# A hybrid trunk layer on one core: the order of the input projection's tiles, and where the last convolution tile's taps stand

## The chip, the cores and the metric

The kernel runs on one core of a Trainium2 chip. The metric is the device time of one execution of the whole program, in microseconds (us), lower is better; the time before is the median of three runs.

## The reference

One layer of a hybrid network runs on 128 context tokens and 512 latent tokens, all in fp32, with a model width of 1024. Cut to what matters here:

```python
h = rms_norm(x, p['norm1_g']) * (1 + sc1) + sh1
z = h @ p['w_in']                     # 2816 columns
z_shift = z[..., :SHIFT_COLS]         # r, k, v (512 each), then decay and rate LoRA (128)
z_g = z[..., SHIFT_COLS:SHIFT_COLS + LORA_G]      # gate, 128 columns
z_conv = z[..., SHIFT_COLS + LORA_G:]             # 2 x 512 columns
y_rwkv, s_new = rwkv7_bidir(z_shift, z_g, s0, p)  # 8 heads x 64, both directions
y_conv = conformer_conv(z_conv, p)    # u = a * sigmoid(b), depthwise width 31, layer norm, silu
x = x + g1 * (jnp.concatenate([y_rwkv, y_conv], axis=-1) @ p['w_out'])
h = rms_norm(x, p['norm2_g']) * (1 + sc2) + sh2
x = x + g2 * hier_moe(h, p)           # top 2 of 32 experts
```

Each direction of `rwkv7_bidir` shifts r, k and v by one token, forms a decay, a rate and a normalized key per channel, and runs a recurrence over the tokens. The outputs are both normalized token blocks and the final states of the context scan.

## The kernel before, in words

The program writes one instruction stream for each engine; semaphores join them, and each engine executes its own stream in order. It has four stages that follow each other: the front with the input projection, the mixing of tokens (scans), the output projection, and the experts. The change lies in the seam of the first two.

**The projection.** The 2816 columns of z are 22 tiles of 128 columns, listed in their order of computation in `ZTILES` (L234 to L237). For one tile `z_tile` (L510) issues 16 fp32 matmuls of 128x320 on TensorE (PE), 8 for each half of the 640 tokens, into two of four PSUM banks. Two sets of banks alternate, so tile n waits until ScalarE (ACT) and VectorE (DVE) have taken tile n-2: `s_zeva` and `s_zevd`, L515 and L516. `z_taken_by_scalar` (L297) and `z_taken_by_vector` (L394) take it. Of an "rkv" or "lora" tile ACT copies the tokens up to 320 (L322, L323) and DVE the others (L414). A "cb" tile (second half of the convolution's columns) goes through ACT's sigmoid into `uin` (L316); DVE multiplies the "ca" tile of the same channels into it (L408). A "gate" tile is ACT's alone (L308, L309). For the "cb" tile of convolution tile j = 2 or 3 ACT first waits until the taps of tile j-2 are done (L314). The weights come through a ring of five buffers that SyncE (SP) fills (`win_tile`, L256; from tile 10 on in `sp_mix`, L720).

**The taps.** For each of four convolution tiles DVE sums 31 shifted products over 655 columns, one instruction for each tap (L919, L922, L924). SP stores the sums to memory (`cst`, L729).

**The units.** The scans are five units: (direction, two head pairs) four times for the latent tokens, and one for the context. Unit 0 is direction 0 with head pairs 0 and 1, unit 1 direction 0 with pairs 2 and 3. Head pairs 0 and 1 need the rkv tiles 0, 1, 4, 5, 8, 9; pairs 2 and 3 need 2, 3, 6, 7, 10, 11. The preparation of a unit goes: shifts of r, k, v (ACT L811, DVE L950), two LoRA products (PE L1162, ACT L821), squares (ACT L830), a running sum (DVE L958), the norm (PE L1171, DVE L966), logarithm and exponentials on ACT (L839 to L847), `kn` (L973), `kp` (L981 to L984), `ar` (L992 to L995), `bk` (L998 to L1002); then the grams on PE (L1184), which need `ar` and `bk`, and their masking on DVE (L1010); the bonus sums (PE L1171, DVE L1025); turns of two operands (PE L1196, ACT L854 and L856); `mv` (PE L1206, ACT L876); the inversion of the triangular blocks, five groups of small DVE instructions (inv0 to inv4, L1048 to L1059), whose input goes through memory (SP L736, L745) and whose output too (SP L749, L754); then `place` and two merges (PE L1225, L1228, L1231). Then come the unit's eight chained steps X, T, S, Y, which start with the state copy at L1087 and the matmul at L1248.

**The order.** A hand-written table decides the streams. Every event has a place on a line on which unit u begins its chain at u; `PLACES` (L600) gives them for each engine, `Z_PLACES` (L598) the places of the 22 tiles, `ADA_PLACES` (L599) those of the last eight blocks of the modulation projection (PE L492 and L507, DVE L391), and `tap_place` (L639) those of the taps. `order` (L643) sorts the events of one engine by place (DVE and ACT handle tile n 0.05 later than PE computes it). So nothing waits for a clock, but every event waits for all those before it on its engine:

```python
placed += [(Z_PLACES[n] + late, ("z", n, 0)) for n in range(NZ)]
placed += [(tap_place(j, k), ("tap", j, k)) for j in range(4) for k in range(CW)]
```

Of the kernel before, what the change touches and what calls it, by code (L numbers as in the profile page):

```python
# [80 lines left out]
def build(nc, ins, consts, pos, outs):  # L81
    ctx = ExitStack()
    with ctx:
# [148 lines left out]
            return ins["x_prompt"][0] if i == 0 else ins["x_sample"][0, (i - 1) * P:i * P, :]  # L232

        ZTILES = [("lora", 12)]  # L234
        ZTILES += [(n, 14 + j + 4 * (n == "cb")) for j in range(4) for n in ("cb", "ca")]
        ZTILES += [("gate", 13)]
        ZTILES += [("rkv", 4 * m + j) for i in (0, 2) for m in range(3) for j in (i, i + 1)]  # L237
        NZ = len(ZTILES)
        ZDONE = {tile: n + 1 for n, (_, tile) in enumerate(ZTILES)}
        HALF = T // 2  # L240
# [322 lines left out]
        def steps(u):  # L563
            return 2 if u == NU - 1 else 8
# [30 lines left out]
        INVERT = ["inv0", "inv1", "inv2", "inv3", "inv4", "invstore", "place", "merge_y", "merge_z"]  # L595
        CHAIN = ["X", "T", "S", "Y"]
        ENGINES = ("pe", "act", "dve", "sp", "pool")
        Z_PLACES = [-3.2 + 0.1 * n for n in range(16)] + [-1.40, -1.2, -1.0, -0.73, -0.68, -0.62]  # L598
        ADA_PLACES = [-3.2 + 0.1 * n + 0.03 for n in range(8)]  # L599
        PLACES = {  # L600
            "ar": (-0.122, -0.167, -0.029, -0.109, -0.119),
            "bk": (0.131, -0.081, 0.057, -0.107, -0.084),
# [35 lines left out]

        def tap_place(j, k):  # L639

            return -2.93 + 0.25 * j + 0.008 * k

        def order(engine):  # L643

            col = ENGINES.index(engine)
            placed = [(u - 2 + PLACES[ev][col], (ev, u, 0)) for u in range(NU) for ev in EARLY]
            placed += [(u - 1 + PLACES[ev][col], (ev, u, 0)) for u in range(NU) for ev in FILL + INVERT]
            placed += [(u + (i + PLACES[ev][col]) / steps(u), (ev, u, i))
                       for u in range(NU) for i in range(steps(u)) for ev in CHAIN]
            if engine in ("pe", "act", "dve"):  # L650
                late = 0.0 if engine == "pe" else 0.05
                placed += [(Z_PLACES[n] + late, ("z", n, 0)) for n in range(NZ)]
            if engine in ("pe", "act"):
                placed += [(at, ("ada", 4 + n, 0)) for n, at in enumerate(ADA_PLACES)]
            if engine in ("pe", "dve"):
                placed += [(at + 0.09, ("join", 4 + n, 0)) for n, at in enumerate(ADA_PLACES)]
                placed += [(-3.13, ("init", 0, 0))]
            if engine in ("act", "dve"):
                placed += [(-3.145, ("xl", 0, 0))]
            if engine == "sp":  # L660
                placed += [(Z_PLACES[n - NWIN] + 0.01, ("w", n, 0)) for n in range(10, NZ)]
                placed += [(Z_PLACES[n] + 0.07, ("zst", n, 0)) for n in range(NZ) if ZTILES[n][0] == "gate"]
                placed += [(tap_place(j, CW) + 0.01, ("cst", j, 0)) for j in range(4)]
            if engine == "dve":
                placed += [(tap_place(j, k), ("tap", j, k)) for j in range(4) for k in range(CW)]
            return [e for _, e in sorted(placed, key=lambda x: x[0])] + [("final", NU - 1, 0)]
# [11 lines left out]
        for _ev, _u, _ in order("pe"):  # L678
            for _use, _bank in USES.get(_ev, ()):
                FILLED[_u, _use] = len(FILLED) + 1  # L680
                READ[_u, _use] = 1 + sum(BANK[x] == _bank for _, x in READ)
# [35 lines left out]
        def sp_mix():  # L717
            sp = nc.sync
            for ev, u, i in order("sp"):
                if ev == "w":  # L720
                    sp.wait_ge(s_zmm, u - NWIN + 1)
# [51 lines left out]
        def act_mix(chain):  # L773
            act = nc.scalar
            for ev, u, i in order("act"):
                if ev == "z":
                    z_taken_by_scalar(chain, u)
# [1466 lines left out]
```

How the kernel before makes its waits and increments, by code:

```python
    def __call__(self, ins):  # L69
        self.n += 1
        ins.then_inc(self.sem, 1)
        self.eng.wait_ge(self.sem, self.n)
# [1 line left out]
    def announce(self, ins, sem, n):  # L75
        ins.then_inc(sem, 1)
        self.eng.wait_ge(sem, n)
# [164 lines left out]
        def ada_load(m):  # L243
            sp = nc.sync
            if m >= NADA:
                sp.wait_ge(s_adamm, m - NADA + 1)
            sp.dma_start(adaw[:, m % NADA], ins["ada_w"][m]).then_inc(s_adaw[m % NADA], 16)
            if m >= 4:
                if m == 4:
                    sp.wait_ge(s_xT, TILES)
                if m >= 6:
                    sp.wait_ge(s_modblk, m - 5)
                sp.dma_start(adab[0:2, m % 2],
                             ins["ada_b"][0:1, m * 512:(m + 1) * 512].broadcast_to([2, 512])).then_inc(s_adab[m % 2], 16)
# [5 lines left out]
        def sp_front():  # L260
# [11 lines left out]
                sp.dma_start(SL[0:64, a].rearrange("v (h k) -> v h k", h=2),  # L272
                             ins["state_rwkv"][0, 0, a // 4, 2 * (a % 4):2 * (a % 4) + 2].rearrange("h v k -> v h k")
                             ).then_inc(s_sl, 16)
            win_tile(0)
            win_tile(1)
            ada_load(3)
            for m in range(4, 12):
                ada_load(m)
                n = m - 2
                if n >= NWIN:
                    sp.wait_ge(s_zmm, n - NWIN + 1)
                win_tile(n)
# [1 line left out]
        def ada_taken(chain, m):  # L285
            act = nc.scalar
            act.wait_ge(s_adamm, m + 1)
            if m >= 2:
                act.wait_ge(s_modT, m - 1)
```

## Time and profile before

| what | value |
|---|---|
| median of 3 runs | 1381.35 us (1379.21 to 1381.46) |
| profiled execution | 1384.91 us |
| its span in the trace | 1383.1 us |
| mean granted TensorE clock in it | 0.805 |
| PE busy | 1004.3 us, 73% |
| PE weight load busy | 616.2 us, 45% |
| DVE busy | 616.1 us, 45% |
| ACT busy | 303.9 us, 22% |
| POOL busy | 99.3 us, 7% |
| DMA moved | 215.79 MB, mean 156 GB/s |

The profiled execution is 3.6 us above the median of the others, and its span leaves out 1.8 us of it. Start times of rows count from the start of the span. Busy shares are means over the whole span; the stages differ much from each other, so they are read stage by stage. In a timeline row the number in brackets is how long the engine sat idle before the row, and behind the arrow stands what ended that. A matmul in fp32 shows as two records, so a tile of 16 matmuls reads x32.

### The profile page before, as it was taken

The page shows a single profiled execution, that of the slowest core. Times are in us where ns is not written, and L with a number is a line of the kernel's source. Part 1 is how long each engine was busy: PE and PEld are TensorE (multiplying, and loading weights), DVE is VectorE, ACT ScalarE, POOL GpSimd, SP SyncE. Part 2 cuts the span into 40 slices and gives each one's busy share as a digit, 9 for nine tenths or more (in the row PEclk, how much of TensorE's full clock was granted, in tenths as well). Part 3 has the DMA queues.
Part 4 walks back from the last instruction along what each step waited for, and adds up shares of the span by engine and source line. Part 5 has one row for each costly group of instructions (what it writes and reads, how often), then busy time and mean ns, then how long its engine had stood idle before and what let it go on. Part 6 is the DMA issues. An engine that isn't in the chain of part 4 may idle for free. (4 is left out here: it accounts for less than half of the span.)

```text
span 1383.1 us, 15924 instructions
## 1 busy us (share of the span) xinstructions
PE 1004.3 (73%) x6111; PEld 616.2 (45%) x6111; DVE 616.1 (45%) x1276; ACT 303.9 (22%) x517; POOL 99.3 (7%) x82
## 2 busy tenths in 40 slices
PE   1699988985686778768675699605978888788820
PEld 1355555663565646667663345502323333343310
DVE  2318997455666776877424233260111111111125
ACT  2320000416153352732115311001100010011001
POOL 0000000010000101001000000041111111011131
PEclk9799999998665757556577798756999999999975
DMA  9825421110001111011409011145999999665543
GB/s 339 301 105 228 159 78 56 31 23 9 10 22 16 24 16 24 1 17 24 155 12 365 40 46 46 46 185 192 409 419 420 419 415 416 246 235 204 209 140 137
DMA packets 81415, 215.79 MB, mean 156 GB/s; under 512 B 48406, under 2 KB 48784, under 8 KB 64448
## 3 DMA queue, kind: packets, MB, share of 16 engines
q1 hardware_dynamic: 71040, 196.13, 37.7%
q0 software_dynamic: 7520, 10.63, 2.2%
q10 hardware_dynamic: 2783, 8.06, 1.6%
q8 instruction: 47, 0.77, 0.2%
q14 instruction: 25, 0.20, 0.0%
HBM read 206.96 MB, written 22.51 MB: 166 GB/s over the span
## 5 line engine op out<-in xcount | busy, mean ns | idle before, releaser
L522 PE MATMUL bank<-arena 128*128 128x320 f32 x704 | 200.7, 445 | 14.3 <-DVE arena L414 6.1
L522 PEld LDWEIGHTS bank<-arena 128*128 128x128 f32 x704 | 135.3, 194 | 81.4 <-issue 29.9
L1968 PE MATMUL bank<-arena 128*64 128x512 f32 x512 | 128.8, 661 | 29.4 <-DMA arena<-in_expert_w_up 28.4
L922 DVE SCALAR_TENSOR_TENSOR arena<-arena 128x655 f32<-128x655 f32 x116 | 104.6, 902 | 4.6 <-DVE arena L922 0.2
L1968 PEld LDWEIGHTS bank<-arena 128*64 128x64 f32 x512 | 44.3, 152 | 113.1 <-issue 111.7
L1449 PE MATMUL bank<-arena 128*128 128x512 f32 x160 | 78.7, 655 | 11.6 <-issue 11.6
L2049 DVE TENSOR_TENSOR arena<-arena,bank 128x256 f32<-128x256 f32 x16 | 6.7, 422 | 154.7 <-ACT arena L2023 154.7
L1885 PE MATMUL bank<-arena 128*128 128x512 f32 x128 | 61.9, 640 | 12.9 <-DMA arena<-in_expert_w_up 7.2
L1990 PE MATMUL bank<-arena 128*64 128x512 f32 x256 | 60.2, 613 | 9.8 <-DVE arena L2052 9.8
L884 ACT ACTIVATE arena<-bank 64x128 f32<-64x128 f32 (+1 forms) x68 | 19.9, 292 | 171.6 <-PE bank L1257 170.3
L1449 PEld LDWEIGHTS bank<-arena 128*128 128x128 f32 x160 | 33.4, 212 | 54.2 <-issue 54.2
L1248 PE MATMUL bank<-arena 64*64 64x64 f32 x320 | 24.5, 291 | 43.4 <-DVE arena L1107 35.7
L1135 POOL TENSOR_TENSOR arena<-arena 128x2048 f32<-128x2048 f32 x5 | 18.0, 3609 | 437.6 <-PE bank L1184 437.6
L1257 PE MATMUL bank<-arena 64*64 64x64 f32 x320 | 37.0, 284 | 14.4 <-DVE arena L1091 14.4
L1954 PE MATMUL bank<-arena 128*128 128x128 f32 x128 | 19.3, 296 | 36.6 <-DMA arena<-tokens_for_experts,arena 36.6
L1885 PEld LDWEIGHTS bank<-arena 128*128 128x128 f32 x128 | 25.5, 204 | 44.2 <-issue 39.9
L1257 PEld LDWEIGHTS bank<-arena 64*64 64x64 f32 x320 | 31.2, 189 | 27.6 <-DVE arena L1091 17.2
L1059 DVE TENSOR_TENSOR arena<-arena 128x56 f32<-128x56 f32 (+22 forms) x155 | 40.7, 263 | 5.3
L1057 DVE TENSOR_TENSOR arena<-arena 128x56 f32<-128x56 f32 (+22 forms) x155 | 40.5, 261 | 5.3
L1248 PEld LDWEIGHTS bank<-arena 64*64 64x64 f32 x320 | 18.6, 188 | 47.6 <-DVE arena L1107 38.7
L1954 PEld LDWEIGHTS bank<-arena 128*128 128x128 f32 x128 | 16.1, 195 | 49.1 <-issue 49.1
L1225 PE MATMUL bank<-arena 32*32 32x32 f32 x320 | 18.1, 236 | 26.5 <-ACT arena L863 26.5
(287 smaller groups left out, 1527.4 us busy)
## 6 DMA issues: line engine op xcount, KB each, us to landing
arena<-in_expert_w_gate SPq DMA_DIRECT2D x40, 1024.0 KB, 16.3
arena<-in_expert_w_up SPq DMA_DIRECT2D x40, 1024.0 KB, 22.3
arena<-in_expert_w_down SPq DMA_DIRECT2D x40, 1024.0 KB, 20.3
arena<-in_ada_w SPq DMA_DIRECT2D x12, 2048.0 KB, 10.2
arena<-in_w_in SPq DMA_DIRECT2D x22, 512.0 KB, 3.6
arena<-expert_rows SPq DMA_DIRECT2D x10, 512.0 KB, 8.4
arena<-in_x_sample SPq DMA_DIRECT2D x8, 512.0 KB, 7.6
arena<-in_w_out SPq DMA_DIRECT2D x1, 4096.0 KB, 14.8
```

Of the source, the lines that this page charges most:

```text
L522: mm = nc.tensor.matmul(psum[4 + 2 * (n % 2) + half][:, 0:HALF], wring[:, n % NWIN, k], hT[:, k, half * HALF:(half + 1) * HALF], start=(k ...
L884: ins_ = nc.scalar.activation(SAV[b][0:64, i::steps(u), C * h:C * h + C], psum[6 + h][0:64, 0:n * C].rearrange("p (n c) -> p n c", c=C), A ...
L922: chain(nc.vector.scalar_tensor_tensor(acc, src, w, acc, ALU.mult, ALU.add))
L1057: chain(nc.vector.tensor_tensor(tmp, UL[:, 0:t, t:t + 1].broadcast_to(w), WI[:, t:t + 1, j0:16].broadcast_to(w), ALU.mult))
L1059: ins_ = nc.vector.tensor_tensor(WI[:, 0:t, j0:16], WI[:, 0:t, j0:16], tmp, ALU.add)
L1248: mm = nc.tensor.matmul(psum[6 + h][0:64, k * C:(k + 1) * C], AR[b][r, gc_, 0:C], ST[r, i % 2, k, :], start=True, stop=True)
L1257: mm = nc.tensor.matmul(psum[6 + h][0:64, k * C:(k + 1) * C], GM[b][0:64, GC * h + gc_, 0:C], XS[0:64, at:at + C], start=True, stop=True)
L1449: mm = nc.tensor.matmul(psum[2 * (i % 2) + n][:, :], lhs, wout[:, c, n * 512:(n + 1) * 512], start=(c == 0), stop=(c == 7))
L1885: mm = nc.tensor.matmul(psum[2 + s][:, :], xeT[:, s, c], gu[:, :, c, :], start=(c == 0), stop=(c == KD - 1))
L1954: mm = nc.tensor.transpose(psum[c // 4][:, (c % 4) * P:(c % 4 + 1) * P], xe[:, n % NG, c::KD], ident)
L1968: mm = nc.tensor.matmul(psum[2 + n % 2][r, :], xeT[:, n % 2, c, r], gu[:, :, c, :], start=(c == 0), stop=(c == KD - 1))
L1990: mm = nc.tensor.matmul(psum[5 + h][r, :], hidT[:, n % 2, c, r], wd[:, c, h * 512:(h + 1) * 512], start=(c == 0), stop=(c == 1))
```

## The change

It changes the order of the 22 tiles, and the places of tiles, modulation blocks and taps:

- **Order of the tiles.** Before: lora, the eight tiles of convolution tiles 0 to 3 (cb, then ca, of each), gate, rkv of head pairs 0 and 1, rkv of pairs 2 and 3. Now: lora, the six of convolution tiles 0 to 2, rkv of pairs 0 and 1 (n = 7 to 12), the two of convolution tile 3 (n = 13, 14), gate (n = 15), rkv of pairs 2 and 3 (n = 16 to 21).
- **Places of the tiles and blocks.** All begin 0.3 later, which alone moves nothing against each other; of the last ones the places relative to unit 0's preparation change.
- **Places of the taps.** The 31 taps of convolution tile 3 get places from -1.3 on, steps of 0.012: among unit 0's preparation.

```diff
--- before.py
+++ after.py
@@ -232,9 +232,10 @@
             return ins["x_prompt"][0] if i == 0 else ins["x_sample"][0, (i - 1) * P:i * P, :]
 
         ZTILES = [("lora", 12)]
-        ZTILES += [(n, 14 + j + 4 * (n == "cb")) for j in range(4) for n in ("cb", "ca")]
-        ZTILES += [("gate", 13)]
-        ZTILES += [("rkv", 4 * m + j) for i in (0, 2) for m in range(3) for j in (i, i + 1)]
+        ZTILES += [(n, 14 + j + 4 * (n == "cb")) for j in range(3) for n in ("cb", "ca")]
+        ZTILES += [("rkv", 4 * m + j) for m in range(3) for j in (0, 1)]
+        ZTILES += [("cb", 21), ("ca", 17), ("gate", 13)]
+        ZTILES += [("rkv", 4 * m + j) for m in range(3) for j in (2, 3)]
         NZ = len(ZTILES)
         ZDONE = {tile: n + 1 for n, (_, tile) in enumerate(ZTILES)}
         HALF = T // 2
@@ -595,8 +596,8 @@
         INVERT = ["inv0", "inv1", "inv2", "inv3", "inv4", "invstore", "place", "merge_y", "merge_z"]
         CHAIN = ["X", "T", "S", "Y"]
         ENGINES = ("pe", "act", "dve", "sp", "pool")
-        Z_PLACES = [-3.2 + 0.1 * n for n in range(16)] + [-1.40, -1.2, -1.0, -0.73, -0.68, -0.62]
-        ADA_PLACES = [-3.2 + 0.1 * n + 0.03 for n in range(8)]
+        Z_PLACES = [-2.9 + 0.1 * n for n in range(13)] + [-1.5, -1.38, -1.2, -1.0, -0.74, -0.70, -0.68, -0.63, -0.58]
+        ADA_PLACES = [-2.9 + 0.1 * n + 0.03 for n in range(8)]
         PLACES = {
             "ar": (-0.122, -0.167, -0.029, -0.109, -0.119),
             "bk": (0.131, -0.081, 0.057, -0.107, -0.084),
@@ -638,7 +639,7 @@
 
         def tap_place(j, k):
 
-            return -2.93 + 0.25 * j + 0.008 * k
+            return -2.63 + 0.26 * j + 0.008 * k if j < 3 else -1.3 + 0.012 * k
 
         def order(engine):
 
@@ -654,9 +655,9 @@
                 placed += [(at, ("ada", 4 + n, 0)) for n, at in enumerate(ADA_PLACES)]
             if engine in ("pe", "dve"):
                 placed += [(at + 0.09, ("join", 4 + n, 0)) for n, at in enumerate(ADA_PLACES)]
-                placed += [(-3.13, ("init", 0, 0))]
+                placed += [(-2.83, ("init", 0, 0))]
             if engine in ("act", "dve"):
-                placed += [(-3.145, ("xl", 0, 0))]
+                placed += [(-2.845, ("xl", 0, 0))]
             if engine == "sp":
                 placed += [(Z_PLACES[n - NWIN] + 0.01, ("w", n, 0)) for n in range(10, NZ)]
                 placed += [(Z_PLACES[n] + 0.07, ("zst", n, 0)) for n in range(NZ) if ZTILES[n][0] == "gate"]
```

**On DVE, at the start of unit 0's preparation** (L922 and L923 taps, L414 and L415 copies of rkv tiles, L950 and L951 shifts, L409 the multiplications of a "ca" tile, L958 and L959 the running sum). Before:

```order
L922 SCALAR_TENSOR_TENSOR arena<-arena 128x655
L924 SCALAR_TENSOR_TENSOR arena<-arena 128x655
L414 COPY arena<-bank 128x320 x3
L950 SCALAR_TENSOR_TENSOR arena<-arena 128x512 x6
L414 COPY arena<-bank 128x320
L958 SCALAR_TENSOR_TENSOR arena<-arena 128x512 x2
L966 TENSOR_SCALAR arena<-bank 128x512 x2
L973 SCALAR_TENSOR_TENSOR arena<-arena 128x512 x2
L414 COPY arena<-bank 128x320
```

Now:

```order
L925 SCALAR_TENSOR_TENSOR arena<-arena 128x655
L415 COPY arena<-bank 128x320 x3
L951 SCALAR_TENSOR_TENSOR arena<-arena 128x512 x6
L409 TENSOR_TENSOR arena<-arena,bank 128x128
L409 TENSOR_TENSOR arena<-arena,bank 128x192
L409 TENSOR_TENSOR arena<-arena,bank 128x320
L959 SCALAR_TENSOR_TENSOR arena<-arena 128x512 x2
L967 TENSOR_SCALAR arena<-bank 128x512 x2
L920 TENSOR_SCALAR arena<-arena 128x655
L923 SCALAR_TENSOR_TENSOR arena<-arena 128x655 x6
L974 SCALAR_TENSOR_TENSOR arena<-arena 128x512 x2
L923 SCALAR_TENSOR_TENSOR arena<-arena 128x655 x9
```

The last taps are no longer ahead of the shifts; behind the six shifts stand the three multiplications of the "ca" tile of convolution tile 3, then running sum, norm, and the taps in pieces between `kn`, `kp`, `ar` and `bk`.

**On PE, from the grams of unit 0 on** (L1184 and L1185 the grams, L522 and L523 projection tiles of 16, L1171 and L1172 the bonus sums, L1196 and L1197 the two turns, L1206 and L1207 `mv`). Before:

```order
L522 MATMUL bank<-arena 128x320 x32
L1184 MATMUL bank<-arena 128x128 x32
L522 MATMUL bank<-arena 128x320 x16
L1171 MATMUL bank<-arena 128x512 x2
L522 MATMUL bank<-arena 128x320 x16
L1196 MATMUL bank<-arena 128x128 x16
L522 MATMUL bank<-arena 128x320 x16
L1196 MATMUL bank<-arena 128x128 x16
L1206 MATMUL bank<-arena 64x64 x32
L1162 MATMUL bank<-arena 128x512 x4
```

Now:

```order
L523 MATMUL bank<-arena 128x320 x32
L1185 MATMUL bank<-arena 128x128 x32
L523 MATMUL bank<-arena 128x320 x32
L1172 MATMUL bank<-arena 128x512 x2
L523 MATMUL bank<-arena 128x320 x16
L1197 MATMUL bank<-arena 128x128 x16
L523 MATMUL bank<-arena 128x320 x16
L1197 MATMUL bank<-arena 128x128 x16
L523 MATMUL bank<-arena 128x320 x16
L1207 MATMUL bank<-arena 64x64 x32
L1163 MATMUL bank<-arena 128x512 x4
```

Behind the grams stand five projection tiles instead of three; two are ahead of the bonus sums instead of one, and the last is behind the second turn and ahead of `mv`.

**On DVE, from the masking of the grams to the inversion** (L1010 and L1011 masking, L1025 and L1026 bonus, L1048 to L1057 and L1049 to L1058 the inversion's start). Before:

```order
L1010 TENSOR_TENSOR arena<-bank,arena 128x512 x8
L1025 TENSOR_TENSOR arena<-bank,arena 128x512 x2
L1048 MEMSET arena 128x512
L1050 MEMSET arena 64x16 x2
L1057 TENSOR_TENSOR arena<-arena 128x31
```

Now:

```order
L1011 TENSOR_TENSOR arena<-bank,arena 128x512 x8
L1026 TENSOR_TENSOR arena<-bank,arena 128x512 x2
L415 COPY arena<-bank 128x320
L1049 MEMSET arena 128x512
L1051 MEMSET arena 64x16 x2
L1058 TENSOR_TENSOR arena<-arena 128x31
```

A copy of a projection tile (n = 17) now stands between bonus and inversion.

## Rows read from the trace of the kernel before

**Rows 1.** Stretches: start:end, length, busy us (count) of PE, PEld, DVE, ACT, POOL, clock, DMA.
```profile
170.00:248.00 78.00, 65.83 (x229) 44.18 (x230) 60.59 (x73) 5.49 (x18) 0.52 (x1) 0.96 0.21 65
...
364.00:738.00 374.00, 277.45 (x3128) 227.39 (x3128) 244.84 (x630) 135.18 (x238) 14.44 (x4) 0.64 0.15 37
```
**Rows 2.** Timeline of DVE, 180 to 283 us: start, us, line, tiles, shapes, [idle before].
```profile
180.31 1.20 DVE L408 TENSOR_TENSOR arena<-arena,bank 128x128 f32<-128x128 f32 x3
181.55 18.82 DVE L922 SCALAR_TENSOR_TENSOR arena<-arena 128x655 f32<-128x655 f32 x20
200.40 0.90 DVE L924 SCALAR_TENSOR_TENSOR arena<-arena 128x655 f32<-128x655 f32 x1
...
238.89 0.49 DVE L414 COPY arena<-bank 128x320 f32<-128x320 f32 x1 [6.70 <-PE bank L522]
247.51 0.49 DVE L414 COPY arena<-bank 128x320 f32<-128x320 f32 x1 [8.12 <-PE bank L522]
249.54 4.70 DVE L950 SCALAR_TENSOR_TENSOR arena<-arena 128x512 f32<-128x512 f32 x6 [1.55 <-ACT arena L811]
...
258.77 2.49 DVE L958 TENSOR_TENSOR_SCAN arena<-arena 128x512 f32<-128x512 f32 x2
...
269.80 1.54 DVE L973 SCALAR_TENSOR_TENSOR arena<-arena 128x512 f32<-128x512 f32 x2 [7.09 <-ACT arena L847]
...
275.59 1.23 DVE L992 SCALAR_TENSOR_TENSOR arena<-arena 128x1024 f32<-128x1024 f32 x1
...
281.38 1.54 DVE L1002 SCALAR_TENSOR_TENSOR arena<-arena 128x512 f32<-128x512 f32 x2
```
**Rows 3.** Timeline of PE, 190 to 340 us, same columns.
```profile
193.90 10.54 PE L522 MATMUL bank<-arena 128*128 128x320 f32 x32 [3.39 <-DVEq L400]
...
229.94 17.46 PE L522 MATMUL bank<-arena 128*128 128x320 f32 x64 [1.23 <-DVE arena L414]
247.33 1.99 PE L1162 MATMUL bank<-arena 64*128 64x512 f32 x8
...
281.44 6.59 PE L1184 MATMUL bank<-arena 64*128 64x128 f32 x64 [4.36 <-issue]
...
296.68 1.88 PE L1171 MATMUL bank<-arena 128*128 128x512 f32 x4
...
317.37 1.91 PE L1196 MATMUL bank<-arena 128*128 128x128 f32 x16
320.73 3.91 PE L1206 MATMUL bank<-arena 64*64 64x64 f32 x64 [1.45 <-ACT arena L856]
...
334.31 3.78 PE L1171 MATMUL bank<-arena 128*128 128x512 f32 x4 [5.78 <-ACT arena L830]
```
**Rows 4.** Timeline of DVE, 297 to 364 us.
```profile
298.67 0.69 DVE L1025 TENSOR_TENSOR arena<-bank,arena 128x512 f32<-128x512 f32 x1 [0.17 <-PE bank L1171]
...
307.28 0.49 DVE L414 COPY arena<-bank 128x320 f32<-128x320 f32 x1 [3.70 <-PE bank L522]
...
317.64 0.49 DVE L414 COPY arena<-bank 128x320 f32<-128x320 f32 x1 [2.16 <-PE bank L522]
322.61 3.12 DVE L950 SCALAR_TENSOR_TENSOR arena<-arena 128x512 f32<-128x512 f32 x4 [4.47 <-ACT arena L811]
...
336.49 0.69 DVE L966 TENSOR_SCALAR arena<-bank 128x512 f32<-128x512 f32 x1 [2.25 <-PE bank L1171]
...
342.25 0.18 DVE L1059 TENSOR_TENSOR arena<-arena 128x16 f32<-128x16 f32 x1
...
363.83 0.23 DVE L1087 COPY arena<-arena 128x128 f32<-128x128 f32 x1
```
**Rows 5.** Timeline of ACT, 328 to 333 us.
```profile
328.60 1.28 ACT L821 ACT_TABLE_LOAD   x1
329.89 2.85 ACT L821 ACTIVATE arena<-bank,arena 128x512 f32<-128x512 f32 x4
```
**Rows 6.** Timeline of PE, the projection's first tile.
```profile
65.64 11.89 PE L522 MATMUL bank<-arena 128*128 128x320 f32 x32 [2.14 <-ACT arena L373]
```

## The prediction

> **What bounds the kernel now.** I read the stretches first, then the timelines of DVE, PE and ACT around the seam, each row's bracket before its busy time. From 364 to 738 us the scans run: PE is busy 277 of 374 us at a granted clock of 0.64, DVE 245 [rows 1]. The chain X, T, S, Y goes round between engines there, and its order is the same in both programs. It starts with the state copy at 363.83 [rows 4]. Everything behind it follows it, up to the end; so the question is when that copy starts.
>
> Before it, three stretches have different limits. (1) Up to 201.3 us DVE sets the pace: from 180.31 to 201.3 it has no gap [rows 2], and PE waits 3.39 us before a tile because DVE's place for an earlier tile stands behind taps [rows 3]. From 170 to 248 us DVE is busy 60.6 of 78 us [rows 1]. (2) From 231 to 281 us DVE waits: 6.70 and 8.12 us for tiles, 1.55 for a shift, 7.09 for ACT's exponentials [rows 2]. That is the room for the taps. PE meanwhile computes tiles that nobody needs yet, and waits only 4.36 us before the grams at 281.44 [rows 3]. (3) Behind the grams PE is full up to 317.37 and beyond, with three tiles between its other work [rows 3], and DVE, which has to invert the blocks, waits for those tiles' copies: 3.70 and 2.16 us, then 4.47 for ACT's shift [rows 4]. So the seam is bound by DVE first, by the preparation's own latency in the middle, by PE at the end.
>
> **The change part by part.** No instruction on DVE or PE is added or removed; the count of ACT's table loads stays the same too. What counts is the order.
>
> *Up to the last tap of convolution tile 2.* DVE ended it at 201.30 [rows 2]. Now the multiplications of a "ca" tile (181.55 - 180.31 = 1.24 us) are not ahead of it, but the copies of three rkv tiles are (0.52 each, the 0.49 of the row and its gap): +0.3, so 201.6. The next copy ends at 202.1, and PE may start tile 12. PE's idle time before tile 11, about 3 us, takes the place of the 3.39 us; that tile again runs partly at the lower clock (10.54 us for one, where two take 17.46 at full clock [rows 3]), but still ends before 202.1.
>
> *PE up to tile 14.* A tile takes (247.33 - 229.94) / 2 = 8.70 us, the LoRA products 1.9 [rows 3]. Tile 12 starts at 202.1, tile 13 at 210.8, LoRA at 219.5, tile 14 at 221.4, and it ends at 230.2. The shifts start from tile 12: before, from copy 247.51 to the sixth shift's end 254.24 were 6.7 us [rows 2]; now they end at 217.7, **37 us earlier**.
>
> *The new wait on DVE.* Behind the shifts stand the multiplications of tile 14. DVE waits for it from 217.7 to 230.2: **12.5 us idle**. Queued behind are running sum, norm, all the taps of convolution tile 3. This is a good part of the room that the change wanted to fill.
>
> *From there to the grams.* Multiplications 1.24; running sum and norm 3.94 (from 258.77 to 262.71, where the wait of 7.09 begins [rows 2]): 235.4. ACT's norm and exponentials take 7.09: `kn` starts at 242.5, and the first seven taps (0.65 + 6 x 0.94 = 6.3) lie inside that wait. A tap is (200.40 - 181.55) / 20 = 0.94. From `kn` to the third instruction of `bk` were 281.38 - 269.80 = 11.6 us with two tile copies; now one copy, 11.1, and 23 taps between, 21.7. `bk` is ready at 275.3, PE's grams start at 275.4 instead of 281.44: **6.0 us earlier** [rows 2, 3]. PE has finished tiles 15 and 16 by 249.3 and waits 26 us for them, while five tiles instead of three are still to be computed.
>
> *Behind the grams.* Grams 6.5 (281.9), tiles 17 and 18 17.4 (299.3), then the bonus sums: 296.68 before [rows 3], 2.6 us later now. DVE ended the bonus 2.68 us after that start, at 299.36 [rows 4]: now 302.0. The copy of tile 17 stands behind it (302.5), and tile 19 needs its banks: PE, free at 301.1, waits 1.5 us. Tile 19 302.6 to 311.3, turn 1.75, tile 20 to 321.8, turn, tile 21 to **332.2**; before, the last tile ended at 317.37. `mv` starts at 332.2 instead of 320.73 [rows 3].
>
> *DVE.* inv1 and inv2 took from 307.80 to 315.48, 7.7 us, behind a tile's copy [rows 4]; now from 311.9 to 319.6. Then it waits for tiles 20 and 21: the last copy ends at 332.8, two shifts of unit 1 3.15 (335.9), inv3, shift of v and running sum 8.5 (325.76 to 334.24) to 344.4. The norm needs ACT: `mv`'s copies end 0.6 behind PE's (336.7), shift of v 1.5, sigmoids 2.85, squares 1.5: 342.6; PE's norm starts at 342.7, DVE's 2.18 later as before (334.31 to 336.49 [rows 3, 4]), at 344.9. From there to inv4's end were 342.43 - 336.49 = 5.9: 350.8 instead of 342.43, **8.4 later**. What follows (inverse through memory, place, merges) is the same in both, 21.4 us [rows 4]: state copy at 372.2.
>
> *ACT's table load.* The gate's sigmoid now comes behind the exponentials and loads its table at 242.4, while ACT has nothing to do; the load of 1.28 us at 328.60 falls away, since the table is there [rows 5]. In the sum it is left out; with it the squares would end at 343.9, and the end would be 1.3 us later. The Trainium skill (ScalarE: Activation LUTs, What ACT_TABLE_LOAD costs) puts a switch at about 2.66 us with its drain; the row has the next activation 0.01 us behind the load, and I go by the row.
>
> *SP, POOL and the rest at nothing.* SP issues the weights of tiles 13 to 21 behind the end of the tile five before, and PE runs 25 us behind it. The store of convolution tile 3 now stands ahead of the store of the grams; its tap ends at 277.8, before the masking does. The scale on POOL follows the grams. The inversion's input is back from memory before the bonus ends, as before. If one of these covers went, it would cost a few us.
>
> **The sum**: 8.4 us later, 1384.9 + 8.4 = 1393.3 for the profiled execution. That stands 3.6 above the median of the runs shown, so the forecast against it is 1381.35 + 8.4, **1389.8 us**, slower by 0.6%.
>
> **Rivals.**
> *The lead of the grams is kept.* If the inversion alone decided the state copy, the 6.0 us would go through: 1381.4 - 6.0 = 1375.4, faster. For it: the inversion is a DVE chain, and DVE still has gaps behind the grams. Against it: those gaps are waits for tiles, which stand ahead of inv1 and inv3 in DVE's order. It decides only if the grams start before 275.4 - 8.4 = 267.0, that is, if two thirds of the wait of 12.5 us aren't there. Chance 0.05.
> *The two cancel*: half of that wait, or less delay behind `mv`, leaves 1381 within 0.2% (2.8 us, about what a measurement can tell from no change). Chance 0.07.
> *The lower clock bites PE's queue.* PE is idle for 26 us before the grams. When it came from a pause before the first tile, that tile took 11.89 us instead of 8.8 [rows 6], 3.1 more at half the clock (1.2 of 2.4 GHz). The grams also followed a pause before (4.36 us), so some of it is in their 6.59 us and in the sum; a tile behind them at the low level, and another after the waits for ACT, would add 1.7 to 5: 1391.5 to 1395. Chance 0.18. The Trainium skill (TensorE: Matmul & The Clock Gate, HAM oscillation) warns of just such idle gaps, after which PE restarts cold; by that rule the order is bad for PE, which is behind it.
> *The change doesn't do what it says*, no taps under the preparation: the streams show that they are there; 0.01, with the middle case.
>
> The forecast itself, 1387 to 1391.5, has 0.69. So faster by over 0.2%: 0.05; within 0.2%: 0.08; slower: 0.87. The range from 1385.0 to 1394.0 takes in the forecast's own and most of the clock case.
>
> **What would show it.** Right: shifts of unit 0 end near 218 and DVE then waits some 12 us on the "ca" multiplications; grams near 275 with about 26 us of PE idle before; last tile's copy on DVE near 332; state copy near 372; no table load before the sigmoids of unit 1. Wrong: grams before 267, or a state copy before 364; then the queue of tiles behind the grams was not what held the inversion, or DVE did not wait for tile 14. From the state copy to the end the two traces should differ by less than 3 us; if not, something in the scans moved that I hold fixed.

## The result and the profile after

The changed kernel takes **1390.53 us** (median, 1389.46 to 1391.15), the kernel before 1380.37 on the same chip (1377.37 to 1385.19). The ratio is 1.0068, with a 95% interval from 1.0053 to 1.0084: slower by 0.7%. The profiled execution took 1390.63 us, 1388.8 of it in the span, at a mean granted clock of 0.801.

The two stretches that the change turns round, in the view of stretches of the changed kernel:

```profile
202.00:248.00 46.00, 46.00 (x170) 30.87 (x168) 22.04 (x28) 18.94 (x26) 0.00 (x0) 1.00 0.20 60
248.00:275.00 27.00, 0.78 (x6) 0.48 (x6) 25.89 (x29) 0.61 (x2) 0.00 (x0) 0.57 0.09 32
```

PE runs without a gap for 46 us and then does next to nothing for 27, in which DVE is full. The timeline of DVE there (lines count one more than before; L409 multiplies a "ca" tile, L951 shifts, L959 is the running sum, L923 a tap, L1003 the last of `bk`, L1026 the bonus):

```profile
200.55 1.02 DVE L415 COPY arena<-bank 128x320 f32<-128x320 f32 x2
210.14 0.49 DVE L415 COPY arena<-bank 128x320 f32<-128x320 f32 x1 [8.58 <-PE bank L523]
212.19 4.81 DVE L951 SCALAR_TENSOR_TENSOR arena<-arena 128x512 f32<-128x512 f32 x6 [1.55 <-ACT arena L812]
229.48 1.20 DVE L409 TENSOR_TENSOR arena<-arena,bank 128x128 f32<-128x128 f32 x3 [12.49 <-PE bank L523]
230.72 2.49 DVE L959 TENSOR_TENSOR_SCAN arena<-arena 128x512 f32<-128x512 f32 x2
...
241.75 1.54 DVE L974 SCALAR_TENSOR_TENSOR arena<-arena 128x512 f32<-128x512 f32 x2 [0.81 <-ACT arena L848]
243.32 8.52 DVE L923 SCALAR_TENSOR_TENSOR arena<-arena 128x655 f32<-128x655 f32 x9
...
274.49 1.54 DVE L1003 SCALAR_TENSOR_TENSOR arena<-arena 128x512 f32<-128x512 f32 x2
...
299.57 0.69 DVE L1026 TENSOR_TENSOR arena<-bank,arena 128x512 f32<-128x512 f32 x1 [16.73 <-PE bank L1172]
...
310.76 0.49 DVE L415 COPY arena<-bank 128x320 f32<-128x320 f32 x1 [4.89 <-PE bank L523]
...
331.48 0.49 DVE L415 COPY arena<-bank 128x320 f32<-128x320 f32 x1 [9.87 <-PE bank L523]
...
371.45 0.23 DVE L1088 COPY arena<-arena 128x128 f32<-128x128 f32 x1
```

The shifts end at 217.00, against 254.24 before [rows 2], and the new wait of 12.49 us for tile 14 stands behind them. The wait of 7.09 for ACT [rows 2] is down to 0.81, filled by seven taps. The timeline of PE:

```profile
220.51 8.88 PE L523 MATMUL bank<-arena 128*128 128x320 f32 x32
...
230.94 17.39 PE L523 MATMUL bank<-arena 128*128 128x320 f32 x64
274.55 3.79 PE L1185 MATMUL bank<-arena 64*128 64x128 f32 x32 [26.22 <-issue]
278.57 2.62 PE L1185 MATMUL bank<-arena 64*128 64x128 f32 x32 [0.23 <-DVE arena L1011]
281.11 17.49 PE L523 MATMUL bank<-arena 128*128 128x320 f32 x64
298.44 1.88 PE L1172 MATMUL bank<-arena 128*128 128x512 f32 x4
301.80 8.85 PE L523 MATMUL bank<-arena 128*128 128x320 f32 x32 [1.47 <-DVE arena L415]
...
322.60 8.78 PE L523 MATMUL bank<-arena 128*128 128x320 f32 x32
331.31 3.94 PE L1207 MATMUL bank<-arena 64*64 64x64 f32 x64
```

The grams start at 274.55 instead of 281.44 [rows 3], behind 26.22 us in which PE had nothing to do. Then five tiles stand between them and `mv`, where three did. The timeline of ACT shows the moved table load, and that none is left ahead of unit 1's sigmoids (compare [rows 5]):

```profile
241.66 1.28 ACT L309 ACT_TABLE_LOAD   x1
...
337.49 2.85 ACT L822 ACTIVATE arena<-bank,arena 128x512 f32<-128x512 f32 x4
```

**Where the time went**, between the two profiled executions. Grams 6.9 us earlier (281.44 to 274.55). From the grams to the last tile's copy on DVE 56.9 us instead of 36.2 (317.64 - 281.44 [rows 3, 4]): 20.7 more, which are two tiles (17.4), the second turn that now stands ahead of the last tile (1.75) and the wait of 1.47. From that copy to the state copy 40.0 us instead of 46.2 (363.83 - 317.64 [rows 4]): 6.2 less. Sum 7.6 later. The last tile now stands behind the second turn of operands instead of ahead of it, so ACT's shift is done when the tile comes (4.47 us of DVE's wait go, [rows 4]). DVE's wait ahead of the norm falls from 2.25 [rows 4] to 0.42, with the table load of 1.28 gone from ACT's work ahead of it. The two waits together are 6.3 us, and so the 6.2:

```profile
344.09 0.69 DVE L967 TENSOR_SCALAR arena<-bank 128x512 f32<-128x512 f32 x1 [0.42 <-PE bank L1172]
```

The front runs up to 3 us earlier or later from one profiled execution to the next (the second tile starts at 77.05 in the earliest of the ten, e4, and at 79.95 in the latest, before). So I count from the start of the second tile on PE (79.95 in the profile of before, 79.02 in that of after) to the state copy: 283.88 before, 292.43 after, **8.55 us later**. From the state copy to the end of the span are 1019.3 and 1017.4 us.

### The profile page after: what moved, and what is told of

Same layout as the page of the kernel before. It is cut to its first block and busy times, and to the rows that moved or that the text cites. A ratio compares the mean times of both kernels' runs of the same rounds, so it can differ in the third digit from the quotient of the medians.

```text
span 1388.8 us, 15922 instructions
## 1 busy us (share of the span) xinstructions
PE 996.0 (72%) x6111; PEld 613.4 (44%) x6111; DVE 616.4 (44%) x1276; ACT 303.9 (22%) x517; POOL 99.0 (7%) x82
## 5 line engine op out<-in xcount | busy, mean ns | idle before, releaser
L523 PE MATMUL bank<-arena 128*128 128x320 f32 x704 | 198.6, 441 | 7.5 <-DVE arena L415 5.4
L523 PEld LDWEIGHTS bank<-arena 128*128 128x128 f32 x704 | 134.3, 193 | 73.2 <-issue 20.9
L1969 PE MATMUL bank<-arena 128*64 128x512 f32 x512 | 125.7, 647 | 31.1 <-DMA arena<-in_expert_w_up 30.2
L923 DVE SCALAR_TENSOR_TENSOR arena<-arena 128x655 f32<-128x655 f32 x116 | 104.7, 902 | 4.5 <-DVE arena L923 0.2
L1450 PE MATMUL bank<-arena 128*128 128x512 f32 x160 | 78.7, 655 | 11.6 <-issue 11.6
L1991 PE MATMUL bank<-arena 128*64 128x512 f32 x256 | 58.5, 599 | 9.4 <-DVE arena L2053 9.4
L1450 PEld LDWEIGHTS bank<-arena 128*128 128x128 f32 x160 | 33.4, 212 | 54.2 <-issue 54.2
L1185 PE MATMUL bank<-arena 64*128 64x128 f32 x320 | 29.9, 341 | 30.2 <-issue 26.2
L1886 PEld LDWEIGHTS bank<-arena 128*128 128x128 f32 x128 | 25.4, 204 | 44.3 <-issue 40.0
L1058 DVE TENSOR_TENSOR arena<-arena 128x56 f32<-128x56 f32 (+22 forms) x155 | 40.6, 262 | 5.3
L1185 PEld LDWEIGHTS bank<-arena 64*128 64x128 f32 x320 | 26.1, 242 | 33.0 <-issue 32.1
```

The lines of the kernel that those rows point to most:

```text
L523: mm = nc.tensor.matmul(psum[4 + 2 * (n % 2) + half][:, 0:HALF], wring[:, n % NWIN, k], hT[:, k, half * HALF:(half + 1) * HALF], start=(k ...
L923: chain(nc.vector.scalar_tensor_tensor(acc, src, w, acc, ALU.mult, ALU.add))
L1058: chain(nc.vector.tensor_tensor(tmp, UL[:, 0:t, t:t + 1].broadcast_to(w), WI[:, t:t + 1, j0:16].broadcast_to(w), ALU.mult))
L1185: mm = nc.tensor.matmul(psum[BANK[f"g{q + h}"]][:, n * P:(n + 1) * P], BK[r, gc_, :], AR[b][r, gc_, :], start=True, stop=True)
L1450: mm = nc.tensor.matmul(psum[2 * (i % 2) + n][:, :], lhs, wout[:, c, n * 512:(n + 1) * 512], start=(c == 0), stop=(c == 7))
L1886: mm = nc.tensor.matmul(psum[2 + s][:, :], xeT[:, s, c], gu[:, :, c, :], start=(c == 0), stop=(c == KD - 1))
```

## The experiments

All in one table. "Seam" is that distance, second tile on PE to state copy, less the 283.88 of before; "medians" is the kernel's median less the one of before on its chip. Line numbers in the rows of an experiment lie higher by the lines that its edit inserts.

| kernel | seam, us | medians, us | median, us | ratio to before (95%) |
|---|---|---|---|---|
| the change | +8.55 | +10.2 | 1390.53 | 1.0068 (1.0053 to 1.0084) |
| e1_taps_alone | +13.49 | +16.0 | 1396.37 | 1.0116 (1.0094 to 1.0137) |
| e2_two_tiles_ahead | -8.25 | -7.3 | 1373.00 | 0.9950 (0.9931 to 0.9968) |
| e3_bonus_first | +7.97 | +10.0 | 1390.30 | 1.0068 (1.0047 to 1.0088) |
| e4_mult_later | +5.80 | +5.7 | 1386.08 | 1.0051 (1.0028 to 1.0074) |
| e5_inversion_first | +5.13 | +5.9 | 1386.62 | 1.0045 (1.0028 to 1.0062) |
| e6_split_taps | -19.50 | -18.9 | 1361.86 | 0.9859 (0.9828 to 0.9889) |
| e7_before_again | +0.04 | | 1383.40, one run | |
| e8_combined | -21.50 | -21.0 | 1359.73 | 0.9834 (0.9802 to 0.9866) |

In all eight kernels with a median the two columns agree within 2.6 us. To within that it carries the prediction's first claim: what the seam does, the kernel does.

**e1_taps_alone.** The order of tiles of before, and only the taps of convolution tile 3 moved:

```diff
-            return -2.93 + 0.25 * j + 0.008 * k
+            return -2.93 + 0.25 * j + 0.008 * k if j < 3 else -1.3 + 0.012 * k
```

> The order of the tiles, and all places but those of the last taps, are those of before; only the 31 taps of convolution tile 3 get the change's places among unit 0's preparation. My theory (what counts is when the grams start and how many tiles PE still has behind them): shifts end near 246 us (8 earlier than 254.2), but running sum and norm follow tile 16 as before, and 23 taps and two copies lie between kn and bk: kn near 260, bk and grams near 293.5 instead of 281.4, with the same three tiles behind. State copy near 376 instead of 363.8, time 12 us above before (1392 to 1394), so slower than the change. Rival (DVE's waits are free room, taps in them cost nothing and leave the stretch ahead of the shifts shorter): state copy 8 us earlier than before, time near 1372.

Measured: 1396.37 us, state copy at 376.61. The timelines of PE (first four rows) and of DVE in this kernel:

```profile
250.49 17.39 PE L522 MATMUL bank<-arena 128*128 128x320 f32 x64
293.80 3.79 PE L1184 MATMUL bank<-arena 64*128 64x128 f32 x32 [25.92 <-issue]
297.81 2.97 PE L1184 MATMUL bank<-arena 64*128 64x128 f32 x32 [0.22 <-DVE arena L1010]
300.70 8.88 PE L522 MATMUL bank<-arena 128*128 128x320 f32 x32
```
```profile
238.30 0.49 DVE L414 COPY arena<-bank 128x320 f32<-128x320 f32 x1 [8.12 <-PE bank L522]
240.34 4.70 DVE L950 SCALAR_TENSOR_TENSOR arena<-arena 128x512 f32<-128x512 f32 x6 [1.55 <-ACT arena L811]
...
295.30 0.90 DVE L924 SCALAR_TENSOR_TENSOR arena<-arena 128x655 f32<-128x655 f32 x1
```

With the tiles where they were, the shifts come only 9.2 us earlier (240.34 against 249.54 [rows 2]), and 21.7 us of taps (23 of them; seven lie in ACT's wait, the last behind `bk`) stand between them and `bk`: the grams come 12.4 later. From the grams to the last copy are 36.6 us (36.2 before), from there to the state copy 46.2, as before. So the taps in the preparation cost by themselves. Of the 37 us by which the change brings the shifts forward they give 9.2; the other 28 come with the tile order, which also puts two more tiles behind the grams. The tile order can't be run with the taps where they were, since the taps of convolution tile 3 need tile 14, which the new order puts behind the first pairs.

**e2_two_tiles_ahead.** The changed kernel with three of the six tiles of pairs 2 and 3 in PE's pause instead of one (the gate is there in both), so three behind the grams, as in the kernel before:

```diff
-        ... + [-1.5, -1.38, -1.2, -1.0, -0.74, -0.70, -0.68, -0.63, -0.58]
+        ... + [-1.5, -1.38, -1.2, -1.12, -1.06, -0.98, -0.68, -0.63, -0.58]
```

> The change, with tiles 16, 17 and 18 placed earlier on all engines, so that PE computes 17 and 18 in its pause before the grams and has three tiles behind them, as before. My theory: grams start near 275 to 276 (two copies of 0.5 more ahead of them), the last tile ends near 313 to 315, state copy near 358 (363.8 less the 6 us lead of the grams), 13 to 14 us below the change: 1376 to 1378, and 4 to 6 below the kernel before. Rival (the taps between kn, ar and bk are what costs, and the tiles behind the grams are hidden): the grams do not start earlier than in the change, so nothing is gained, 1390. Rival on the clock (a pause of 26 us before the grams costs PE its speed behind it): filling the pause gains at most the 1 to 3 us by which grams and tiles 17 and 18 ran slower.

Measured: 1373.00 us, faster than both kernels. PE in this kernel:

```profile
247.40 8.85 PE L523 MATMUL bank<-arena 128*128 128x320 f32 x32 [0.78 <-ACT arena L324]
258.23 8.85 PE L523 MATMUL bank<-arena 128*128 128x320 f32 x32 [1.98 <-DVE arena L415]
273.35 3.79 PE L1185 MATMUL bank<-arena 64*128 64x128 f32 x32 [6.26 <-issue]
```

Counted from the second tile the grams start where they do in the changed kernel (196.0 us behind it, 195.5 there), so what is gained lies behind them: the last copy comes 39.6 us behind the grams instead of 56.9, the state copy 40.0 behind it (352.96), as in the changed kernel. The direction was expected, but the state copy came about 5 us earlier than I had written. 1.7 of them are the front's, whose second tile started that much earlier. For the rest, the expectation had from the grams to the state copy the 82.4 us of before, and they are 79.6: 3.4 more up to the last copy, with one turn and waits for the masking more ahead of it, and 6.2 less behind it. The two tiles are the whole slowdown and more.

**e3_bonus_first.** The changed kernel with the bonus sums on PE directly behind the grams:

```diff
+        MOVED = {('pe', 'bonus', 0): -0.745}
...
+            placed = [(MOVED.get((engine, *e[:2]), at), e) for at, e in placed]
```

> The change, with PE's bonus sums of unit 0 ahead of tile 17 instead of behind tile 18. DVE's bonus then comes near 284 instead of 300, and the inversion starts near 292 instead of 301.8. My theory (the last tile's end on PE holds what follows): only the wait of 1.5 us before tile 19 goes, state copy 1 to 1.5 us earlier, time 1389 to 1390. Rival (the inversion's start decides): state copy 10 us earlier, time near 1380.

Measured: 1390.30 us. PE (first row) and DVE in this kernel:

```profile
282.35 1.96 PE L1175 MATMUL bank<-arena 128*128 128x512 f32 x4 [1.08 <-DVE arena L1014]
```
```profile
283.56 0.69 DVE L1029 TENSOR_TENSOR arena<-bank,arena 128x512 f32<-128x512 f32 x1 [0.62 <-PE bank L1175]
...
293.69 0.48 DVE L1052 MEMSET arena<- 128x512 f32 x1 [0.17 <-DVE arena L415]
```

The inversion starts 8.1 us earlier (293.69; in the changed kernel at 301.83), the seam is 0.6 us shorter. Expected were 1 to 1.5: the wait of 1.47 before tile 19 is gone, but PE now waits 1.08 for the masking, ahead of the bonus sums. The wait of 16.73 on DVE, the longest of the seam, costs next to nothing, and that the inversion starts late doesn't either.

**e4_mult_later.** The changed kernel with the multiplications of tile 14 on DVE behind the running sum instead of ahead of it:

```diff
+        MOVED = {('dve', 'z', 14): -1.307}
```

> The change, with DVE's three multiplications of tile 14 moved from ahead of the running sum to behind it. The running sum (2.5 us) then lies inside the wait of 12.5 us. My theory (that wait is at the head of one chain up to the grams, and every microsecond there goes through the tiles behind them to the state copy): grams 2.5 us earlier (272), state copy 2.5 earlier (369), time 2 to 3 below the change, 1387.5 to 1388.5. Rival (PE's queue or ACT alone decides, DVE ahead of the grams does not): no difference, 1390.5.

Measured: 1386.08 us. DVE in this kernel:

```profile
218.59 2.49 DVE L962 TENSOR_TENSOR_SCAN arena<-arena 128x512 f32<-128x512 f32 x2 [3.60 <-ACT arena L825]
227.47 1.20 DVE L409 TENSOR_TENSOR arena<-arena,bank 128x128 f32<-128x128 f32 x3 [6.40 <-PE bank L523]
```

The seam is 2.75 us shorter, little more than the running sum of 2.49 that now lies inside the wait for tile 14. The median is 4.4 below that of the changed kernel (each less before on its chip), where 2 to 3 were expected; the single runs reach from 1384.25 to 1392.62. The state copy follows the grams one for one: 4.55 earlier in this profile than in that of the change at the grams (270.00), 4.72 at the state copy (366.73).

**e5_inversion_first.** The changed kernel with inv3 and inv4 on DVE ahead of the last tile's copy:

```diff
+        MOVED = {('dve', 'inv3', 0): -0.612,
+                 ('dve', 'inv4', 0): -0.611}
```

> The changed kernel with the third and fourth step of the inversion on DVE ahead of the last tile's copy (places -0.612 and -0.611 instead of behind it). Theory (the last tile's end on PE sets the state copy through the norm and ACT's exponentials; the inversion itself is late by little): DVE has 9.87 us of idle time ahead of the last copy, so the copy stays near 331.5; the inverse is then back from memory before ACT has ended unit 1's exponentials (353.5), and ACT's placing of it can start at 353.5 instead of 356.95. State copy 3.4 earlier, near 368; time 1387.1, 3.4 below the changed kernel. Rival (the inversion alone, held up by the copies of tiles, sets the state copy): its last steps end near 332 instead of 349.9, and the state copy comes 10 or more earlier, 1380 or less. Second rival (the inversion hides behind the exponentials in any case): no change, 1390.5.

Measured: 1386.62 us, state copy at 368.51. ACT in this kernel:

```profile
352.92 1.06 ACT L852 ACTIVATE arena<-arena 128x1024 f32<-128x1024 f32 x1
354.01 2.62 ACT L868 ACTIVATE arena<-arena 32x1024 f32<-32x1024 f32 x2
```

ACT places the inverse directly behind unit 1's exponentials; in the changed kernel it waits 3.46 us for the transfer. The seam is 3.4 shorter, which is the theory's number. The inversion was on the path, but only by that; the exponentials of unit 1, which go by the last tile, stand right behind.

**e6_split_taps.** e2 and e4 together, and the last 14 of the 31 taps put behind the grams (seven end up behind the masking, seven behind the bonus; 13 of them stood ahead of `bk`, the last one behind it already):

```diff
-            ... else -1.3 + 0.012 * k
+            ... else -1.3 + 0.012 * k if k < 17 else -0.83 + 0.004 * k
```

> Two tiles ahead of the grams, as in e2, the multiplications of tile 14 behind the running sum, as in e4, and 14 of the 31 taps of convolution tile 3 taken out from ahead of the grams: seven behind the masking, seven behind the bonus. Theory (DVE's queue ahead of the grams is what PE waits for in e2, 6.26 us at the grams and 1.98 at tile 18, and behind the grams the end goes by PE's queue): PE waits for neither, the grams start near 265.1 instead of 273.35, the last tile's copy comes 39.5 later as in e2, at 304.7, the state copy 40.0 behind it, near 344.7 instead of 352.96; time 8.2 below e2's 1373.0, 1364.8. Rival (the taps behind the grams only move the wait to the inversion, whose chain then sets the end): the inversion starts near 288.5 instead of 291.05, so 2.5 below e2, 1370.5.

Measured: 1361.86 us, state copy at 343.10. PE in this kernel:

```profile
230.65 34.62 PE L523 MATMUL bank<-arena 128*128 128x320 f32 x128
265.20 2.06 PE L1188 MATMUL bank<-arena 64*128 64x128 f32 x32
```

PE computes four tiles in a row and the grams directly behind them, with no pause. Counted from the second tile (1.4 us later here than in e2, from which I had reckoned) the grams come 1.3 earlier than expected, 0.78 of it a wait of e2 that I had not counted, and the state copy 3.0 earlier; the median is 2.9 below the expected one. The other 1.7 are the grams themselves, which run at the full clock without a pause ahead of them (below). No run has the split of the taps alone. If the 2.75 us of e4 hold on top of e2, which is an estimate, the split is worth the other 8.5 of the 11.25 us between the seams of e2 and e6.

**e7_before_again.** The kernel before once more, for its profile.

> The kernel before once more, for its profile alone. It shows how far two profiled executions of one program stand apart: start of the first tile on PE within 2 us of 65.6, from there to the state copy 298.2 within 0.3 us, from the state copy to the last output's scan 374.1 within 2.5 us. If the middle stretch moves by more than 1 us between two executions, the accounting of the 8.4 us by single rows is not worth its tenths.

Measured: from the first tile on PE (64.62) to the state copy (362.72) 298.10 us, in the first profile 298.19; from the second tile 283.92 against 283.88. The waits before the last two tiles' copies come back to the hundredth, 3.70 and 2.16 us. So tenths of the seam may be read. Behind the state copy the expectation missed. The row that stands 374.1 us behind the state copy in the first profile (737.93, the second of four at L1480) stands 377.3 behind it here:

```profile
740.05 0.89 DVE L1480 SCALAR_TENSOR_TENSOR arena<-arena 128x640 f32<-128x640 f32 x1 [4.27 <-ACT arena L1558]
```

That is 3.2 us more, where at most 2.5 was expected; the end of the span comes 1018.9 us behind the state copy, 0.4 less than in the first profile. So single stretches behind the state copy are not to be read to less than some 3 us.

**e8_combined.** e6, with e5's edit, and the last 11 taps of convolution tile 2 behind the first shifts:

```diff
-            return -2.63 + 0.26 * j + 0.008 * k if j < 3 else ...
+            return -2.63 + 0.26 * j + 0.008 * k if j < 2 or j < 3 and k < 20 else -1.51 + 0.0001 * k if j < 3 else ...
```

> e6 with two edits more: the last 11 taps of convolution tile 2 behind the shifts instead of ahead of the copies, and inv3 and inv4 ahead of the last tile's copy as in e5. Theory: the copies come 10 us earlier, PE's wait of 2.92 us before tile 11 goes, and the grams follow it, near 262.5; with e5's gain of 3.4 the state copy comes near 338.6; time 6 below e6, near 1359. Rival (DVE is then full behind the grams: the inversion with its 7.7 us more ahead of the last copy pushes that copy back by as much as it saves): within 1 us of e6.

Measured: 1359.73 us, the fastest, 1.7% below the kernel before; but 2.1 below e6, not 6, and the state copy at 342.18. The time came near the expected one because e6 was faster than expected, not because this step was right. DVE in this kernel:

```profile
190.50 1.02 DVE L415 COPY arena<-bank 128x320 f32<-128x320 f32 x2
201.59 0.49 DVE L415 COPY arena<-bank 128x320 f32<-128x320 f32 x1 [10.07 <-PE bank L523]
210.20 0.49 DVE L415 COPY arena<-bank 128x320 f32<-128x320 f32 x1 [8.12 <-PE bank L523]
...
308.99 1.02 DVE L415 COPY arena<-bank 128x320 f32<-128x320 f32 x2
```

Two things took the rest. PE's wait of 2.93 us before tile 11 ends with a copy that still stands behind taps, so only the next wait, of 0.42, went: grams 185.75 us behind the second tile, 186.48 in e6. And the rival was half right: with inv3 and inv4 ahead of it the last copy starts at 309.5, in e6 at 303.07, and ACT waits 2.25 us for it before its shift of v:

```profile
310.12 1.48 ACT L817 ACTIVATE arena<-arena 128x512 f32<-128x512 f32 x2 [2.25 <-DVE arena L415]
```

So 2.25 of some 3.5 us that the earlier inversion gains are lost again; in e5 DVE had been idle there.

## Why the prediction was right, point by point

Forecast 1389.8 against the median shown, slower; measured 1390.53. That these lie so near is in part luck: the median of before came out 1.0 lower on the larger number of runs (1380.37 for 1381.35), the difference 1.8 larger than the 8.4 of the sum. The mechanism is read from the seam. The profiled execution was expected at 1393.3 and took 1390.63: 0.9 us of that lie ahead of the second tile, 1.9 behind the state copy, and the seam was 8.55 longer where the sum said 8.4.

- **The shifts.** Expected to end at 217.7: 217.00.
- **The new wait on DVE.** Expected 12.5 us for tile 14: 12.49. That it costs and is not free is shown by e4.
- **The grams.** Expected at 275.4 with 26 us of pause on PE: 274.55 and 26.22. From the second tile they are 5.96 us earlier than before, where 6.0 was expected.
- **Behind the grams.** Expected bonus sums at 299.3, a wait of 1.5 before tile 19, `mv` behind the last tile at 332.2: 298.44, 1.47, 331.31. Both times are 0.9 early, as the second tile is. e2 shows the cause: with two tiles moved into the pause the same taps make the kernel faster than before.
- **The inversion and the end.** State copy expected at 372.2: 371.45. The sum ran through inv4 (350.8; 350.0 in the profile) and the way through memory, and e5 shows this to be the path by 3.4 us, with the exponentials next.
- **The table load.** Moved, as expected, to where ACT waits; nothing is left ahead of the sigmoids.
- **Rival "the lead of the grams is kept".** Its point of decision was grams before 267.0. The measured lateness of the state copy gives the same: 274.55 - 7.6 = 266.9. In e4, with the same tiles behind them, the grams stand at 270.00, and it is still slower than before. That the inversion alone decides is ruled out by e3, where it starts 8.1 us earlier and the seam gains 0.6, and by e5, where it ends ahead of the last copy (331.97) and the seam gains 3.4.
- **Rival "the two cancel".** It asked for half of the wait on DVE, or less delay behind `mv`; the wait was there whole (12.49) and the seam 8.55 longer.
- **Rival "the lower clock bites PE's queue".** It did not come. In the changed kernel the first two tiles behind the grams take 17.49 us, tile 19 behind its wait of 1.47 takes 8.85 and the last two 8.78 each, all at a granted clock of 1.00. What the pause costs lies in the grams, and was in the 6.5 us taken from before.
- **Where the text put the weight.** It dwelt on DVE's 12.5 us as "a good part of the room that the change wanted to fill". Using 2.5 of them gives back 2.75 us (e4); PE's pause, which it priced only as a delay behind the grams, could hold two more tiles and gives back 16.8 (e2).
- **Open.** The medians say 10.2 (by the interval 7.3 to 11.6), the seam 8.55. The stretch behind the state copy is 1018.9 to 1019.4 us in the three profiles with the old tile order and 1015.7 to 1017.7 in the seven with the new, which goes the other way. The profiled execution of before stands 4.5 us above the median of the six runs of before, that of the change 0.1 above its own, and the front and the scans differ by some 3 us between profiled executions. No run was made for the 1.6 us between medians and seam, nor for the 2 us behind the state copy, and they are not explained.

## What to carry to other kernels

Work moved into one engine's wait is free only if nothing behind it on that engine is awaited; so list, for both engines, what stands between the gap and the next thing the other one needs. Here the moved taps went with +0.7%, -0.5% or -1.4%: the second by giving PE four tiles instead of two for the pause that the taps caused, the third by splitting the taps as well and filling part of the wait for tile 14, so that PE has no pause ahead of the grams. Ask of a long wait in the profile what its end releases: the longest one of the seam (16.73 us) was worth half a microsecond, the one of 12.49 us as much as the instructions that could be put inside it (2.75), and the pause of 26.22 that the profile puts down to "issue" on PE 16.8.

## What the runs showed of the hardware

**Pauses of 6 to 26 us cost the first grams the same.** The first 32 matmul records of the grams take 3.79 us behind a pause of 6.26 (e2), 23.68 (e4, 3.78), 25.92 (e1) or 26.22 us (the change), and 2.06 without one (e6). In the kernel before, behind 4.36 us, the first 3.79 us of the grams are at a granted clock of 0.50 too. The stretches show the two levels, 0.50 of the clock (1.2 GHz) in the changed kernel and 1.00 (2.4 GHz) in e6:

```profile
274.55:278.34 3.79, 3.79 (x32) 3.49 (x32) 3.65 (x5) 0.00 (x0) 0.00 (x0) 0.50 0.14 54
```
```profile
265.20:267.30 2.10, 2.05 (x33) 1.86 (x32) 1.30 (x3) 0.61 (x2) 0.00 (x0) 1.00 0.00 0
```

So 1.7 us for such a pause, and filling it pays these too, as e6 showed. The Trainium skill (TensorE: Matmul & The Clock Gate, HAM oscillation) says that PE restarts cold behind idle gaps; the trace agrees, and shows here that the loss did not grow with the gap.

**One tap of e6 took 2.76 us instead of 0.90.** It is the first behind the masking, and it runs beside the scaling on GpSimd. The view of the taps' line from 271 us on in e6 (minimum, median and maximum in ns), then the timelines of GpSimd and of DVE:

```profile
L926 DVE SCALAR_TENSOR_TENSOR arena<-arena x13: 901/902/2760, 272.3 to 286.8; 128x655 f32<-128x655 f32 x13
```
```profile
270.74 3.60 POOL L1139 TENSOR_TENSOR arena<-arena 128x2048 f32<-128x2048 f32 x1 [96.08 <-PE bank L1188]
...
272.28 2.76 DVE L926 SCALAR_TENSOR_TENSOR arena<-arena 128x655 f32<-128x655 f32 x1
```

The GpSimd instruction ends at 274.34, the tap at 275.04, 0.70 behind it, so the tap seems to have done most of its work after that. The masking, which reads one operand from PSUM, takes 0.69 for one (at 271.55) beside the same GpSimd instruction. The Trainium skill (SBUF — State Buffer, Who interferes with whom) says that a VectorE instruction with two inputs in SBUF and a GpSimd instruction that reads SBUF shut each other out, the later one waiting; the trace agrees, with 1.86 us here. In e8 the seven taps behind the masking, beside the same GpSimd instruction, again take 8.39 us together, as in e6, where seven in a row of the changed kernel take 6.53. No run was made with the GpSimd instruction elsewhere. The taps of the changed kernel are done before it starts, so the change itself doesn't pay this.
